# Rounding 37 weight pieces of the FFN and the last gate into high and low float32r parts, with three products per tile, in an eight-core hybrid decoder step

## The chip, the cores and the metric

The kernel is one launch on 8 cores of one Trainium2 chip. Every core runs the same program on its own 132 tokens (128 prompt positions and 4 decode tokens); nothing is exchanged between the cores. The metric is device time of the slowest core, in microseconds.

## The reference, cut to what matters

One decoder layer: an input projection, two mixing branches (mLSTM and forgetting attention), their merge, a SwiGLU FFN and a gated input embedding. The change touches the last part:

```
def ffn_and_ple(x, p, g_ffn, w_gu, w_down, g_ple, w_ple_gate, w_ple_proj):
    gu = rmsnorm(x, g_ffn) @ w_gu
    x = x + (jax.nn.silu(gu[..., :D_FF]) * gu[..., D_FF:]) @ w_down
    gate = jax.nn.sigmoid(rmsnorm(x, g_ple) @ w_ple_gate)
    return x + gate * (p.astype(x.dtype) @ w_ple_proj)
```

All of it is in float32; D_MODEL is 1024, D_FF is 2816 (22 tiles of 128), PLE_DIM is 256.

## The kernel before

**Pieces and units.** Weights come from HBM as pieces of 128x1024 float32 (512 KB), eight 128x128 tiles each, in one list, PIECES. UNITS is the list of output tiles: a unit sums the products of its tiles in one PSUM bank and is then read out by VectorE (`evac`). In the late part of the program each unit is 128 output features by the core's 132 tokens. The weight tile is the stationary operand and the activations are the moving one, 132 columns wide. The late units come in this order: `out` (8 units of 8 tiles), `pj` (8 units of 2 tiles, the embedding's projection), `g` and `u` in turn (22 each, 8 tiles, the two halves of w_gu), `dn` (8 units of 22 tiles; its 22 pieces run across unit borders) and `pg` (8 units of 8 tiles, the last gate).

**Two ways to multiply.** The early units (`fk`, `fv`, `mk`, `mv`) split both operands into a high part rounded to float32r and the rest (`wh`, `wl`, `xh`, `xl`) and sum three float32r products (lines 1312 and 1352). All late units use plain float32 products (`own_unit`, line 1299): one call in the code, which shows in the trace as two weight loads and two matmul records.

**What sets the order.** `_steps` writes one list, STEPS, that every engine walks through, doing its own part of each step, so each engine's order is fixed by hand. Units rotate through three PSUM banks: a unit's first matmul waits until the unit three before it was read out (`bank_wait`). Loads on SyncE's queue go into 11 rotating slots (`raw`), each as soon as its slot is free, which is after the last unit that read the piece in it.

**The late units on the other engines.** After an `out` or `dn` unit, VectorE adds the residual (line 1095), ScalarE multiplies by the norm's gain into `x5g` (line 907) and GpSimd sums the squares (lines 724 to 728); one small matmul (line 1591, `sum5` and `sum6`) and ScalarE (lines 788, 790) turn the sum into the norm's scale `rB5`. After `g`, VectorE scales (line 1103) and ScalarE applies SiLU (line 912); after `u`, VectorE scales and GpSimd multiplies into `hid` (line 764). After `pg`: scale (1108), sigmoid (917), product (1110), residual (1111), store.

Of the kernel before, what the change touches and what calls it, by code (L numbers as in the profile page):

```python
# [18 lines left out]
F32 = mybir.dt.float32  # L19
# [8 lines left out]
P = 128  # L28
# [104 lines left out]
FK = [PIECES.index(("fk", 0, part)) for part in range(2)]  # L133


def slot(p):
# [20 lines left out]
def _steps():  # L157
# [59 lines left out]
    for p in range(len(PIECES)):  # L217
        b = BEFORE[p]
        if b is None:
            free = -1 if p < LATE else (EARLY_END if slot(p) < NR + 4 else KV_END)  # L220
        elif b in ORDER:
            free = at[b]
        else:
# [40 lines left out]
def program(nc, a, o):  # L264

    ctx = ExitStack()
    with ctx:
# [106 lines left out]
        mB = take("mB", [P, HM, 3, TO])  # L374
        stx = take("stx", [P, HM, DM + 1])
        past_lf = take("past_lf", [HF, PAST])
        xres = take("xres", [P, KC, TO])
        E = take("E", [P, HM, P])
        E_s = take("E_s", [DS, HM, DS])
# [7 lines left out]
        top[0] = x_base  # L387
        hid = take("hid", [P, NFF, TO])
        assert top[0] <= h_end
        top[0] = x_end  # L390


# [43 lines left out]
        cnew_s = take("cnew_s", [P, HM, DM + 1])  # L436
        pj = take("pj", [P, KC, TO])
        praw = take("praw", [P, PC, TO])
        assert top[0] <= v_end, (top[0], v_end)
        top[0] = v_end  # L440

# [31 lines left out]
        class Own:  # L473
# [40 lines left out]
        t_done, x5g_done, acc5_done, ss5_mm, r5_done = (  # L514
            sem(n) for n in ("t_done", "x5g_done", "acc5_done", "ss5_mm", "r5_done"))
        silu_done, hid_done, gate_done, y_out_done = (sem(n) for n in ("silu_done", "hid_done", "gate_done", "y_out_done"))
        stored = sem("stored")


# [64 lines left out]
        def _(sp):  # L584
# [8 lines left out]
            def load(p):  # L593

                b = BEFORE[p]
                if b is None:
                    if p >= LATE:
                        sp.wait_ge(unit_mm, (EARLY_END if slot(p) < NR + 4 else KV_END) + 1)
                    elif slot(p) >= NL:
                        k = slot(p) - NL + 1  # L600
                        sp.wait_ge(x_lo, k)
                        sp.wait_ge(sq_done, k)
                        sp.wait_ge(xg_done, k)
                elif b in ORDER:
                    lo_wait(sp, b)
                else:
# [160 lines left out]
        def _(act):  # L767
# [17 lines left out]
            def rsqrt(n, *parts):  # L785
# [11 lines left out]
            for kind, i in STEPS:  # L797
# [14 lines left out]
                    nc.scalar.activation(xg[:, i], xraw[:, i, PW:], ACT.Identity, scale=gcol[:, i:i + 1]).then_inc(xg_done, 1)  # L812
                elif kind == "split":
                    split(i)
                elif kind == "normx":
                    act.wait_ge(sq_sum, KC)
                    nc.scalar.copy(sum_hi[:], sq_acc[:]).then_inc(sum_hi_done, 1)
# [66 lines left out]
                elif kind == "mnum":  # L884
                    act.wait_ge(h_done, 1)
                    nc.scalar.activation(qs[:], hb[:], ACT.Square).then_inc(hsq, 1)
                elif kind == "msum":
                    act.wait_ge(hss_mm, 1)
                    rsqrt(DM, *((b[:, 0:2 * TO], b[:, 0:2 * TO], hr) for b in (L0, L1)))
                elif kind == "sig":  # L890

                    out_wait(act, *(("ga", KC - 1), ("gb", KC // 2 - 1), ("gb", KC - 1))[i])
                    gates = z[:, (0, HM + KC, HM + KC + KC // 2)[i]:(HM + KC, HM + KC + KC // 2, HM + 2 * KC)[i]]
                    nc.scalar.activation(gates, gates, ACT.Sigmoid).then_inc(sig_done, 1)
                elif kind in ("norm5", "norm6"):
                    act.wait_ge(ss5_mm, 1 + (kind == "norm6"))
                    rsqrt(D, (SB[:, 0:TO], rB5[:], r5_done))
                    tables("silu_and_others" if kind == "norm5" else "sigmoid_and_others")
                elif kind == "unit":
                    what, c = UNITS[i][:2]  # L900
                    if what in ("out", "dn"):
                        n = c + (KC if what == "dn" else 0)
                        out_wait(act, what, c)
                        g = HM + n
                        if c == 0:
                            tables(LOGS)
                        nc.scalar.activation(x5g[:, c], xres[:, c], ACT.Identity, scale=gains[:, g:g + 1]).then_inc(x5g_done, 1)
                    elif what == "g":
                        out_wait(act, "g", c)
                        if c >= 2:  # L910
                            act.wait_ge(hid_done, c - 1)
                        nc.scalar.activation(zg[:, c % 2], zg[:, c % 2], ACT.Silu).then_inc(silu_done, 1)  # L912
                    elif what == "pg":
                        out_wait(act, "pg", c)
                        if c >= 2:
                            act.wait_ge(y_out_done, c - 1)
                        nc.scalar.activation(zu[:, c % 2], zg[:, c % 2], ACT.Sigmoid).then_inc(gate_done, 1)

        @block.vector
        def _(dve):  # L920
# [103 lines left out]
            def evac(n):  # L1024
# [68 lines left out]
                elif what in ("out", "dn"):  # L1093
                    dve.wait_ge(late2_in, 32)
                    nc.vector.tensor_tensor(xres[:, c], cols, xres[:, c], ALU.add).then_inc(unit_out, 1)  # L1095
                    dve.wait_ge(unit_out, n + 1)
                elif what == "pj":
                    nc.vector.tensor_copy(pj[:, c], cols).then_inc(unit_out, 1)
                elif what in ("g", "u"):
                    dve.wait_ge(r5_done, 1)  # L1100
                    if c >= 2:
                        dve.wait_ge(hid_done, c - 1)
                    nc.vector.tensor_tensor((zg if what == "g" else zu)[:, c % 2], cols, rB5[:], ALU.mult).then_inc(unit_out, 1)  # L1103
                elif what == "pg":
                    dve.wait_ge(r5_done, 2)
                    if c >= 2:
# [2 lines left out]
                    dve.wait_ge(gate_done, c + 1)  # L1109
                    own.step(nc.vector.tensor_tensor(zu[:, c % 2], zu[:, c % 2], pj[:, c], ALU.mult))  # L1110
                    nc.vector.tensor_tensor(yout[:, c], zu[:, c % 2], xres[:, c], ALU.add).then_inc(y_out_done, 1)

            for kind, i in STEPS:
                if kind == "first":
# [158 lines left out]
        def _(pe):  # L1273
# [15 lines left out]

            done_tiles = {}  # L1290

            def own_unit(n, tiles, x, ready=None, upto=None):
# [41 lines left out]
            def unit(n, upto=None):  # L1334
# [36 lines left out]
                    pe.wait_ge(late2_in, 32)  # L1371
                    own_unit(n, [(pieces[0], c % 4 * PLE + k * P) for k in range(PC)], praw)
                elif what in ("g", "u"):
                    own_unit(n, [(pieces[0], k * P) for k in range(KC)], x5g,
                             ready=lambda k: pe.wait_ge(x5g_done, k + 1) if (what, c) == ("g", 0) else None)
                elif what == "dn":
                    own_unit(n, [(DOWN + (c * NFF + k) // 8, (c * NFF + k) % 8 * P) for k in range(NFF)], hid,
                             ready=lambda k: pe.wait_ge(hid_done, k + 1) if c == 0 else None)
                elif what == "pg":
                    own_unit(n, [(pieces[0], k * P) for k in range(KC)], x5g,  # L1380
                             ready=lambda k: pe.wait_ge(x5g_done, KC + k + 1) if c == 0 else None)


            def normx():
# [302 lines left out]
```

## Time and profile before

| | us |
|---|---|
| median of 3 runs (504.13 to 505.04) | 504.57 |
| the profiled execution's own time | 506.69 |
| its span on the slowest core (core 3; the others 501.6 to 502.6) | 504.9 |
| TensorE matmul busy in that span | 495.2 (98%) |
| weight loads busy | 476.2 (94%) |
| VectorE / ScalarE / GpSimd busy | 198.9 / 118.4 / 49.5 |

All eight cores do the same work and end within 3.3 us of each other. "Busy" for TensorE counts any moment in which a matmul is in flight. Matmuls overlap, so a record's own length (276 ns for a float32 one of 132 columns) says little about its cost; the distance from one start to the next does. A weight load (LDWEIGHTS, shown as engine PEld) belongs to every matmul record. The trace shows float32 and float32r alike as f32; which one it is follows from the line: 1299, 1541 and 1591 are float32, while 1312, 1352, 1388, 1389 and 1455 to 1463 are float32r.

### The profile page before, as it was taken

The numbers are of one execution on the slowest core, as the hardware profiler recorded it, in microseconds if no ns is written. First come the engines' busy times: TensorE is split into PE (matmuls) and PEld (weight loads), VectorE is DVE, ScalarE is ACT, GpSimd is POOL, SyncE is SP. The second block draws the span as 40 slices with busy tenths as digits, with TensorE's granted clock in tenths as the row PEclk, the third lists the DMA queues.
The fourth block names the chain that finished last, engine by engine and source line by source line (L and its number), as shares of the span: only waits on it lengthen the run. The fifth ranks groups of instructions, "written<-read, shape, count | busy, mean of one in ns | idle before, by whom it ended". The sixth has DMA issues, their size and how long they took to land.

```text
span 504.9 us, 9386 instructions; the slowest of 8 cores (501.6 to 504.9 us)
## 1 busy us (share of the span) xinstructions
PE 495.2 (98%) x3996; PEld 476.2 (94%) x3996; DVE 198.9 (39%) x452; ACT 118.4 (23%) x185; POOL 49.5 (10%) x89
## 2 busy tenths in 40 slices
PE   7999999999999999999999999999999999999996
PEld 7999989999999989999899986999999999999996
DVE  2874336555964644444434451334221111100005
ACT  4944335222104223112210111301220000010021
POOL 2000101010100100100003300000401111111210
PEclk9899999999999999999999999999999999999999
DMA  7990222012034522223503999657998988988931
GB/s 205 318 313 10 83 84 83 23 27 79 3 103 109 147 64 62 84 64 80 214 1 117 301 329 358 200 170 252 303 317 293 300 291 290 297 290 285 296 123 45
DMA packets 27545, 88.59 MB, mean 175 GB/s; under 512 B 4688, under 2 KB 6236, under 8 KB 27504
## 3 DMA queue, kind: packets, MB, share of 16 engines
q1 hardware_dynamic: 26928, 85.88, 52.8%
q0 software_dynamic: 576, 2.11, 1.4%
q8 instruction: 32, 0.52, 0.4%
q14 instruction: 9, 0.07, 0.1%
HBM read 84.23 MB, written 1.65 MB: 170 GB/s over the span
## 4 chain that ended last, share of the span: by engine, by line
PE 62%; issue 2%; ACT 1%; DVE 1%; ACTq 0%
PE unit_bank L1299 41%; PE unit_bank L1352 10%; PE small_bank L1483 2%; PE turn_pair L1470 1%; PE small_bank L1493 1%; PE unit_bank L1360 1%; PE turn_pair L1519 1%; ACT lg L862 1%; DVE ry L1194 0%; PE logit_pair L1455 0%; ACT kB L858 0%; PE turn_pair L1541 0%; PE small_bank L1541 0%; PE logit_pair L1461 0%; PE logit_pair L1566 0%
## 5 line engine op out<-in xcount | busy, mean ns | idle before, releaser
L1352 PE MATMUL unit_bank<-wh,xh 128*128 128x256 f32 (+1 forms) x384 | 110.4, 288 | 0.0
L1352 PE MATMUL unit_bank<-wh,xl 128*128 128x256 f32 (+1 forms) x384 | 108.3, 282 | 0.0
L1352 PE MATMUL unit_bank<-wl,xh 128*128 128x256 f32 (+1 forms) x384 | 108.3, 282 | 0.0
L1299 PE MATMUL unit_bank<-x5g,raw 128*128 128x132 f32 x752 | 85.9, 276 | 0.0
L1299 PEld LDWEIGHTS unit_bank<-x5g,raw 128*128 128x128 f32 x752 | 85.2, 190 | 0.0
L1352 PEld LDWEIGHTS unit_bank<-wh,xh 128*128 128x128 f32 x384 | 72.4, 189 | 0.1
L1352 PEld LDWEIGHTS unit_bank<-wl,xh 128*128 128x128 f32 x384 | 72.3, 188 | 0.0
L1352 PEld LDWEIGHTS unit_bank<-wh,xl 128*128 128x128 f32 x384 | 72.3, 188 | 0.0
L1299 PEld LDWEIGHTS unit_bank<-xg,raw 128*128 128x128 f32 x304 | 35.8, 190 | 4.7 <-issue 2.8
L1299 PE MATMUL unit_bank<-xg,raw 128*128 128x132 f32 x304 | 39.4, 282 | 0.0
L1299 PE MATMUL unit_bank<-hid,raw 128*128 128x132 f32 x320 | 36.5, 276 | 0.0
L1299 PEld LDWEIGHTS unit_bank<-hid,raw 128*128 128x128 f32 x320 | 36.2, 190 | 0.0
L716 POOL TENSOR_TENSOR wl<-raw,wh 128x1024 fp32r<-128x1024 f32 (+1 forms) x6 | 14.6, 2434 | 184.8 <-ACT wh L783 184.8
L1312 PE MATMUL unit_bank<-xh,wh 128*128 128x344 f32 (+1 forms) x72 | 24.1, 335 | 2.9 <-ACT xh L808 2.4
L1095 DVE TENSOR_TENSOR xres<-unit_bank,xres 128x132 f32<-128x132 f32 x16 | 4.7, 295 | 49.1 <-PE unit_bank L1299 49.1
L1312 PE MATMUL unit_bank<-xh,wl 128*128 128x344 f32 (+1 forms) x72 | 23.4, 326 | 0.0
L912 ACT ACTIVATE zg<-zg 128x132 f32<-128x132 f32 x22 | 6.9, 314 | 69.2 <-DVE zg L1103 69.2
L1312 PE MATMUL unit_bank<-xl,wh 128*128 128x344 f32 (+1 forms) x72 | 20.5, 320 | 0.0
L783 ACT CAST wh<-raw 128x1024 fp32r<-128x1024 f32 (+2 forms) x16 | 16.1, 1041 | 16.7 <-PE unit_bank L1360 15.4
L1103 DVE TENSOR_TENSOR zg<-unit_bank,rB 128x132 f32<-128x132 f32 x22 | 6.5, 296 | 33.3 <-PE unit_bank L1299 33.3
L1103 DVE TENSOR_TENSOR zu<-unit_bank,rB 128x132 f32<-128x132 f32 x22 | 6.5, 296 | 33.1 <-PE unit_bank L1299 33.1
L1123 DVE TENSOR_TENSOR wl<-raw,wh 128x1024 fp32r<-128x1024 f32 (+2 forms) x10 | 16.0, 1601 | 4.7 <-ACT wh L783 4.6
(339 smaller groups left out, 714.3 us busy)
## 6 DMA issues: line engine op xcount, KB each, us to landing
raw<-in_stream SPq DMA_DIRECT2D x115, 512.0 KB, 5.3
raw_last<-in_stream SPq DMA_DIRECT2D x10, 512.0 KB, 4.7
xraw<-in_xT SPq DMA_DIRECT2D x8, 514.0 KB, 12.3
oraw<-in_stream SPq DMA_DIRECT2D x8, 512.0 KB, 9.2
nF<-scratch_fb SPq DMA_DIRECT2D x8, 512.0 KB, 3.6
raw<-in_w_fg SPq DMA_DIRECT2D x2, 544.0 KB, 3.4
kA<-kA SPq DMA_DIRECT2D x4, 256.0 KB, 2.9
kB<-kB SPq DMA_DIRECT2D x4, 224.0 KB, 2.7
```

The costliest lines, as they stand in the source:

```text
L716: nc.gpsimd.tensor_tensor(wl[ORDER[p] % NW][:, 0:w], raw[slot(p)][:, 0:w], wh[ORDER[p] % NW][:, 0:w].bitcast(F32), ALU.subtract).then_inc( ...
L783: nc.scalar.copy(wh[ORDER[p] % NW][:, lo:w], raw[slot(p)][:, lo:w]).then_inc(w_hi, 1)
L862: nc.scalar.activation(lg[:], lg[:], ACT.Exp, bias=nb[:, i % 2:i % 2 + 1]).then_inc(exp_done, 1)
L912: nc.scalar.activation(zg[:, c % 2], zg[:, c % 2], ACT.Silu).then_inc(silu_done, 1)
L1103: nc.vector.tensor_tensor((zg if what == "g" else zu)[:, c % 2], cols, rB5[:], ALU.mult).then_inc(unit_out, 1)
L1123: nc.vector.tensor_tensor(wl[ORDER[i] % NW][:, lo:w], raw[slot(i)][:, lo:w], wh[ORDER[i] % NW][:, lo:w].bitcast(F32), ALU.subtract).then_i ...
L1299: ins = nc.tensor.matmul(bank(n)[:, 0:TO], whole(p)[:, first:first + P], x[:, k], start=k == 0, stop=k == len(tiles) - 1)
L1312: ins = nc.tensor.matmul(bank(n)[:, 0:hi - lo], s, m[:, k, lo:hi], start=k == 0 and j == 0, stop=k == KC - 1 and j == 2)
L1352: ins = nc.tensor.matmul(bank(n)[:, 0:w], s, m[:, cols], start=k == 0 and j == 0, stop=k == KC - 1 and j == 2)
L1360: ins = nc.tensor.matmul(bank(n)[0:SW, 0:w], x_dec[:, k], m[:, cols], start=k == 0 and j == 0, stop=k == KC - 1 and j == 1)
L1470: ins = nc.tensor.transpose(TP[:, j * P:(j + 1) * P], lg[:, j * P:(j + 1) * P], ident[:])
L1483: ins = nc.tensor.matmul(SB[:, 0:P], V[:, j, i // 2].rearrange("p s d -> p (s d)")[:, first:first + P], pT[:, j * P:(j + 1) * P], start=j ...
```

## The change

Of the late weights, 37 pieces go through the rounding that the early ones have: all 22 `g` pieces, the 11 `dn` pieces of even number and the 4 `pg` pieces of odd number, so 296 tiles of 8 per piece. A new step, `round`, makes `ph` on ScalarE (a copy to float32r) and `pl` on VectorE (the difference), in three rotating pairs of buffers; its place in STEPS is behind a unit that ends a few microseconds before the piece is used. The activations get parts too: `x5h` (ScalarE) and `x5l` (VectorE) of `x5g`, `hid_h` (ScalarE) and `hid_l` (VectorE) of `hid`. For a rounded tile `own_unit` issues three products, high by high, low by high, high by low, in place of the one float32 product. A slot of `raw` is then free once the piece is rounded, not once it is used.

```
+ROUNDED = [n for n, p in enumerate(PIECES) if p[0] == "g" or p[0] == "dn" and p[1] % 2 == 0 or p[0] == "pg" and p[1] % 2 == 1]
+NP = 3
+def _rounded_after(p):
+    kind, c = PIECES[p]
+    if kind == "g":
+        return UNIT[(("out", KC - 2), ("pj", KC // 2 - 1))[c]] if c < 2 else UNIT["g", c - 2]
+    if kind == "dn":
+        return UNIT["u", NFF - 3 + c // 2] if c <= 4 else UNIT["dn", c * 8 // NFF - 2]
+    return UNIT["dn", KC - 2 + c // 2] if c <= 3 else UNIT["pg", c - 4]
...
+    for p in reversed(ROUNDED):
+        stream.setdefault(ROUNDED_AT[p], []).insert(0, ("round", p))
...
+            def hid_high(n):
+                act.wait_ge(hid_done, n + 1)
+                nc.scalar.copy(hid_h[:, n], hid[:, n]).then_inc(hid_h_done, 1)
...
+                elif kind == "round":
+                    n = ROUNDED.index(i)
+                    raw_wait(act, i)
+                    if n >= NP:
+                        used_wait(act, ROUNDED[n - NP])
...
+                    nc.scalar.copy(ph[n % NP][:], raw[slot(i)][:, 0:D]).then_inc(piece_hi, 1)
...
                         nc.scalar.activation(x5g[:, c], xres[:, c], ACT.Identity, scale=gains[:, g:g + 1]).then_inc(x5g_done, 1)
+                        nc.scalar.activation(x5h[:, c], xres[:, c], ACT.Identity, scale=gains[:, g:g + 1]).then_inc(x5h_done, 1)
...
+                        if c:
+                            hid_high(c - 1)
...
                     dve.wait_ge(unit_out, n + 1)
+                    for low in ([c - 1] if c else []) + ([c] if c == KC - 1 else []):
+                        dve.wait_ge(x5h_done, (KC if what == "dn" else 0) + low + 1)
+                        nc.vector.tensor_tensor(x5l[:, low], x5g[:, low], x5h[:, low].bitcast(F32), ALU.subtract).then_inc(x5l_done, 1)
...
+                elif kind == "round":
+                    n = ROUNDED.index(i)
+                    dve.wait_ge(piece_hi, n + 1)
+                    nc.vector.tensor_tensor(pl[n % NP][:], raw[slot(i)][:, 0:D], ph[n % NP][:].bitcast(F32), ALU.subtract).then_inc(piece_lo, 1)
...
-                    ins = nc.tensor.matmul(bank(n)[:, 0:TO], whole(p)[:, first:first + P], x[:, k], start=k == 0, stop=k == len(tiles) - 1)
+                    if p in ROUNDED_AT:
+                        (hi, lo), (xhi, xlo), last = rounded(p), parts, k == len(tiles) - 1
+                        nc.tensor.matmul(bank(n)[:, 0:TO], hi[:, first:first + P], xhi[:, k], start=k == 0, stop=False)
+                        nc.tensor.matmul(bank(n)[:, 0:TO], lo[:, first:first + P], xhi[:, k], start=False, stop=False)
+                        ins = nc.tensor.matmul(bank(n)[:, 0:TO], hi[:, first:first + P], xlo[:, k], start=False, stop=last)
+                    else:
+                        ins = nc.tensor.matmul(bank(n)[:, 0:TO], whole(p)[:, first:first + P], x[:, k], start=k == 0, stop=k == len(tiles) - 1)
```

How the order changes in two places. On TensorE, at the first `g` unit, right behind the small matmul of the norm's sum (`sum5`), before:

```order
L1591 MATMUL small_bank<-acc_146,ones 128x132 [waits cn_done,acc5_done]
L1299 MATMUL unit_bank<-x5g,raw_97 128x132 [waits w_in5,x5g_done,unit_out]
L1299 MATMUL unit_bank<-x5g,raw_97 128x132 [waits x5g_done] x7
L1299 MATMUL unit_bank<-x5g,raw_98 128x132 [waits w_in6,unit_out]
```

And in the changed kernel, the same place:

```order
L1676 MATMUL small_bank<-acc_150,ones 128x132 [waits cn_done,acc5_done]
L1380 MATMUL unit_bank<-x5h,ph_178 128x132 [waits piece_lo,x5l_done,unit_out]
L1381 MATMUL unit_bank<-x5h,pl_181 128x132
L1382 MATMUL unit_bank<-x5l,ph_178 128x132
L1380 MATMUL unit_bank<-x5h,ph_178 128x132 [waits x5l_done]
L1381 MATMUL unit_bank<-x5h,pl_181 128x132
```

Each float32 call became three float32r calls of the same 132 columns, and the unit now waits for `x5l` and `piece_lo` where it waited for `x5g` and the load.

On VectorE, from the last `out` units (`xres`) through the `pj` units to the first `g` unit (`zg`), before:

```order
L1095 TENSOR_TENSOR xres<-unit_bank,xres 128x132 [waits late2_in,unit_mm]
L1095 TENSOR_TENSOR xres<-unit_bank,xres 128x132 [waits late2_in,unit_mm,unit_out] x7
L1098 COPY pj<-unit_bank 128x132 [waits unit_mm,unit_out]
L1098 COPY pj<-unit_bank 128x132 [waits unit_mm] x7
```

And in the changed kernel, from the seventh of the eight `out` units on:

```order
L1148 TENSOR_TENSOR xres<-unit_bank,xres 128x132 [waits late2_in,unit_mm]
L1152 TENSOR_TENSOR x5l<-x5g,x5h 128x132 [waits x5h_done,unit_out]
L1192 TENSOR_TENSOR pl_181<-raw_97,ph_178 128x1024 [waits piece_hi]
L1148 TENSOR_TENSOR xres<-unit_bank,xres 128x132 [waits late2_in,unit_mm]
L1152 TENSOR_TENSOR x5l<-x5g,x5h 128x132 [waits x5h_done,unit_out]
L1152 TENSOR_TENSOR x5l<-x5g,x5h 128x132 [waits x5h_done]
L1154 COPY pj<-unit_bank 128x132 [waits unit_mm] x4
L1192 TENSOR_TENSOR pl_182<-raw_99,ph_179 128x1024 [waits piece_hi]
L1154 COPY pj<-unit_bank 128x132 [waits unit_mm] x4
L1159 TENSOR_TENSOR zg<-unit_bank,rB_151 128x132 [waits r5_done,unit_mm]
```

The difference of the first `g` piece stands ahead of the last `out` unit's read-out, and that of the second in the middle of the `pj` units' read-outs; the last two `x5l` stand ahead of the first `pj` read-out.

## Rows read from the trace of the kernel before

**Rows 1.** Busy time in one stretch: us, busy by engine (records), PE clock, DMA share, GB/s.

```profile
367.56:489.96 122.40, 122.40 (x1091) 122.40 (x1090) 15.49 (x53) 13.34 (x34) 16.69 (x37) 1.00 0.86 284
```

**Rows 2.** The chain that ended last, its end: start us, us, what, records.

```profile
367.34 0.23 PE small_bank L1591 x2
367.56 122.40 PE unit_bank L1299 x1088
...
490.19 10.81 PE unit_bank L1299 x96
...
502.03 0.30 DVE yout L1111
```

**Rows 3.** Timeline at line 1541, moving operand of 8 columns: start us, us, what.

```profile
327.70 0.53 PEld L1541 LDWEIGHTS turn_pair<-pT,kvg 128*128 128x128 f32 x4
327.81 0.51 PE L1541 MATMUL turn_pair<-pT,kvg 128*128 128x8 f32 x4
...
328.14 0.42 PEld L1299 LDWEIGHTS unit_bank<-xg,raw 128*128 128x128 f32 x3
```

**Rows 4.** Timeline of PE and of its loads, float32r of 4 columns.

```profile
39.57 0.17 PE L1388 MATMUL turn_pair<-sum_hi,ones 128*128 128x4 f32 x1
...
39.57 0.19 PEld L1389 LDWEIGHTS turn_pair<-sum_lo,ones 128*128 128x128 f32 x1
39.68 0.98 PEld L1299 LDWEIGHTS unit_bank<-xg,oraw 128*128 128x128 f32 x8
```

**Rows 5.** Timeline of PE, float32r of 340 and of 256 columns.

```profile
60.67 0.32 PE L1312 MATMUL unit_bank<-xh,wh 128*128 128x340 f32 x1
...
64.23 0.32 PE L1312 MATMUL unit_bank<-xl,wh 128*128 128x340 f32 x1
...
170.74 0.28 PE L1352 MATMUL unit_bank<-wh,xl 128*128 128x256 f32 x1
...
173.22 0.28 PE L1352 MATMUL unit_bank<-wh,xl 128*128 128x256 f32 x1
```

**Rows 6.** Timeline of PE, one float32r matmul of 128 columns and the next.

```profile
170.32 0.22 PE L1463 MATMUL logit_pair<-kB_own,q 128*128 128x128 f32 x1
170.38 0.23 PE L1464 MATMUL logit_pair<-maskb,identb 128*128 128x128 bf16 x1
```

**Rows 7.** Weight loads of two lines: ns min/median/max, first and last start, form.

```profile
L1463 PEld LDWEIGHTS logit_pair<-kB_own,q x4: 188/188/188, 170.1 to 258.0; 128*128 128x128 f32 x4
...
L1464 PEld LDWEIGHTS logit_pair<-maskb,identb x8: 95/96/98, 155.6 to 258.2; 128*128 128x128 bf16 x8
```

**Rows 8.** Timeline of ACT, DVE and POOL, the early pieces' rounding.

```profile
133.87 2.00 ACT L783 CAST wh<-raw 128x1024 fp32r<-128x1024 f32 x2 [14.45 <-PE unit_bank L1360]
...
137.46 1.21 DVE L1123 TENSOR_TENSOR wl<-raw,wh 128x1024 fp32r<-128x1024 f32 x1
163.90 2.56 DVE L1123 TENSOR_TENSOR wl<-raw,wh 128x1024 fp32r<-128x1024 f32 x1 [0.84 <-ACT wh L783]
...
162.99 2.39 POOL L716 TENSOR_TENSOR wl<-raw,wh 128x1024 fp32r<-128x1024 f32 x1 [25.60 <-ACT wh L783]
```

**Rows 9.** Timeline of DVE, ACT and PE around the last out and the pj units.

```profile
362.03 0.29 DVE L1095 TENSOR_TENSOR xres<-unit_bank,xres 128x132 f32<-128x132 f32 x1 [1.51 <-PE unit_bank L1299]
363.83 0.29 DVE L1095 TENSOR_TENSOR xres<-unit_bank,xres 128x132 f32<-128x132 f32 x1 [1.50 <-PE unit_bank L1299]
...
362.36 0.41 ACT L907 ACTIVATE x5g<-xres,gains 128x132 f32<-128x132 f32 x1 [1.39 <-DVE xres L1095]
...
369.73 0.31 ACT L912 ACTIVATE zg<-zg 128x132 f32<-128x132 f32 x1 [0.17 <-DVE zg L1103]
...
363.57 3.76 PE L1299 MATMUL unit_bank<-praw,raw 128*128 128x132 f32 x32
```

**Rows 10.** Timeline of ACT in the last stage.

```profile
492.19 0.31 ACT L917 ACTIVATE zu<-zg 128x132 f32<-128x132 f32 x1
493.40 0.32 ACT L917 ACTIVATE zu<-zg 128x132 f32<-128x132 f32 x1 [0.90 <-DVE zg L1108]
```

More of the change, by code:

```diff
@@ L133 @@
 FK = [PIECES.index(("fk", 0, part)) for part in range(2)]
+ROUNDED = [n for n, p in enumerate(PIECES) if p[0] == "g" or p[0] == "dn" and p[1] % 2 == 0 or p[0] == "pg" and p[1] % 2 == 1]
[7 more added lines that the diff above has]
+    return UNIT["dn", KC - 2 + c // 2] if c <= 3 else UNIT["pg", c - 4]
+ROUNDED_AT = {p: _rounded_after(p) for p in ROUNDED}
+assert sorted(ROUNDED_AT.values()) == list(ROUNDED_AT.values())
 def slot(p):
@@ L222, in _steps @@
             free = at[b]
+        elif b in ROUNDED_AT:
+            free = ROUNDED_AT[b]
         else:
@@ L376, in program @@
         past_lf = take("past_lf", [HF, PAST])
+        xres_base = top[0]
         xres = take("xres", [P, KC, TO])
@@ L389, in program @@
         assert top[0] <= h_end
+        x5h = take("x5h", [P, KC, TO], F32R)
+        x5l = take("x5l", [P, KC, TO], F32R)
+        hid_l = take("hid_l", [P, NFF, TO], F32R)
+        assert top[0] <= xres_base
+        top[0] = x_end - NFF * TO * 4
+        assert top[0] >= xres_base + KC * TO * 4
+        hid_h = take("hid_h", [P, NFF, TO], F32R)
         top[0] = x_end
@@ L438, in program @@
         praw = take("praw", [P, PC, TO])
+        ph, pl = ([take(f"{name}{i}", [P, D], F32R) for i in range(NP)] for name in ("ph", "pl"))
         assert top[0] <= v_end, (top[0], v_end)
@@ L516, in program @@
         silu_done, hid_done, gate_done, y_out_done = (sem(n) for n in ("silu_done", "hid_done", "gate_done", "y_out_done"))
+        piece_hi, piece_lo, x5h_done, x5l_done, hid_h_done, hid_l_done = (
+            sem(n) for n in ("piece_hi", "piece_lo", "x5h_done", "x5l_done", "hid_h_done", "hid_l_done"))
         stored = sem("stored")
@@ L605, in load @@
                     lo_wait(sp, b)
+                elif b in ROUNDED_AT:
+                    sp.wait_ge(piece_lo, ROUNDED.index(b) + 1)
                 else:
@@ L912, in _ @@
                         nc.scalar.activation(zg[:, c % 2], zg[:, c % 2], ACT.Silu).then_inc(silu_done, 1)
+                        if c:
+                            hid_high(c - 1)
+                    elif (what, c) == ("u", NFF - 1):
+                        hid_high(c)
                     elif what == "pg":
@@ L1103, in evac @@
                     nc.vector.tensor_tensor((zg if what == "g" else zu)[:, c % 2], cols, rB5[:], ALU.mult).then_inc(unit_out, 1)
+                    if what == "u" and c:
+                        hid_low(c - 1)
+                        if c == NFF - 1:
+                            hid_low(c)
                 elif what == "pg":
@@ L1111, in evac, with hid_low @@
                     nc.vector.tensor_tensor(yout[:, c], zu[:, c % 2], xres[:, c], ALU.add).then_inc(y_out_done, 1)
+            def hid_low(n):
+                dve.wait_ge(hid_h_done, n + 1)
+                nc.vector.tensor_tensor(hid_l[:, n], hid[:, n], hid_h[:, n].bitcast(F32), ALU.subtract).then_inc(hid_l_done, 1)
             for kind, i in STEPS:
@@ L1290, in _, with rounded, own_unit @@
             done_tiles = {}
-            def own_unit(n, tiles, x, ready=None, upto=None):
+            last_rounded = [-1]
+            def rounded(p):
+                i = ROUNDED.index(p)
+                if i > last_rounded[0]:
+                    pe.wait_ge(piece_lo, i + 1)
+                    last_rounded[0] = i
+                return ph[i % NP], pl[i % NP]
+            def own_unit(n, tiles, x, ready=None, upto=None, parts=None):
                 begin, end = done_tiles.get(n, 0), upto or len(tiles)
@@ L1373, in unit @@
                 elif what in ("g", "u"):
-                    own_unit(n, [(pieces[0], k * P) for k in range(KC)], x5g,
-                             ready=lambda k: pe.wait_ge(x5g_done, k + 1) if (what, c) == ("g", 0) else None)
+                    own_unit(n, [(pieces[0], k * P) for k in range(KC)], x5g, parts=(x5h, x5l),
+                             ready=lambda k: pe.wait_ge(x5l_done, k + 1) if (what, c) == ("g", 0) else None)
                 elif what == "dn":
-                    own_unit(n, [(DOWN + (c * NFF + k) // 8, (c * NFF + k) % 8 * P) for k in range(NFF)], hid,
-                             ready=lambda k: pe.wait_ge(hid_done, k + 1) if c == 0 else None)
+                    own_unit(n, [(DOWN + (c * NFF + k) // 8, (c * NFF + k) % 8 * P) for k in range(NFF)], hid, parts=(hid_h, hid_l),
+                             ready=lambda k: (pe.wait_ge(hid_l_done if k < 8 or k >= 16 else hid_done, k + 1)) if c == 0 else None)
                 elif what == "pg":
-                    own_unit(n, [(pieces[0], k * P) for k in range(KC)], x5g,
-                             ready=lambda k: pe.wait_ge(x5g_done, KC + k + 1) if c == 0 else None)
+                    own_unit(n, [(pieces[0], k * P) for k in range(KC)], x5g, parts=(x5h, x5l),
+                             ready=lambda k: pe.wait_ge((x5g_done, x5l_done)[c], KC + k + 1) if c < 2 else None)
             def normx():
```

3 lines of the change are left out of this document (added).

## The prediction

> **What bounds the kernel now.** I read the chain that ended last first. Its last 135 us are TensorE at line 1299 almost alone: 1088 records in 122.40 us without a gap, then 96 in 10.81 us, then the read-out of the last unit [rows 2]. That is 122.40 / 1088 = 112.5 ns from record to record, and a float32 tile is two records, 225 ns. The busy times of the same stretch say what is not the bound: VectorE works 15.5 us of 122.4, ScalarE 13.3, the DMA engines are 86% occupied, and TensorE's granted clock is 1.00, the level of 2.4 GHz [rows 1]. So the late part is priced by records times 112.5 ns, and the question is what a record of the new kind costs.
>
> I then looked for what makes 112.5 ns. Two things could: streaming 132 columns, or loading 128x128 weights. Line 1541 tells them apart, since its moving operand has only 8 columns. Its four loads start at 327.70 and the load behind them at 328.14, so 0.44 / 4 = 110 ns for each, though there is next to nothing to stream [rows 3]. A 128x128 load of four-byte weights therefore holds the load path for 110 to 112.5 ns, whatever is streamed. The same holds for float32r: behind its matmul of 4 columns the next load starts at 39.68, after one at 39.57, again 110 ns [rows 4].
>
> Last, the streaming price of float32r. From 60.67 to 64.23 there are 23 starts of 340 columns, 155 ns each; from 170.74 to 173.22 there are 21 of 256 columns, 118 ns each [rows 5]. The slope is 37 / 84 = 0.44 ns for a column, so 132 columns would stream in about 118 - 124 x 0.44 = 63 ns. A float32r matmul of 128 columns whose successor starts 60 ns later, with its weights already there, agrees [rows 6]. So for a narrow float32r matmul the stream is short and the load is not.
>
> **The change, part by part.**
>
> 1. *TensorE.* 37 pieces of 8 tiles are 296 tiles. Each drops two float32 records (2 x 112.5 = 225 ns) and gets three float32r records. Each of the three has its own 128x128 weights to load, the high part twice. The price of one does not show in the trace at 132 columns, so it is bounded: below by 107 ns of load (0.43 / 4, as the starts are given to 0.01 us) [rows 3], above by the 118 ns of the 256-column float32r record [rows 5], since fewer columns can hardly take longer. I take 112.5, the spacing of the present stream, which the 8-column loads match: three are 337.5 ns. The tile gets 112.5 ns longer, and 296 x 112.5 ns = **33.3 us**, all of it on the path, as TensorE has no gap there. The ends are 296 x (321 - 225) = 28.4 us and 296 x (354 - 225) = 38.2 us.
>
>  The Trainium skill, "TensorE: Matmul & The Clock Gate", section "LDWEIGHTS (loading the stationary operand)", puts a load at columns / 1.2, 107 ns for 128 columns. By that estimate the three records take 320 ns and this term is 28.1 us; the trace's 110 to 112.5 ns lie a little above it.
>
> 2. *Rounding 37 pieces.* A copy to float32r of 128x1024 takes 1.00 us on ScalarE (two in 2.00), the difference 1.21 us on VectorE, and 2.56 us where GpSimd subtracts at the same time (162.99 to 165.38) [rows 8]. In the `g`/`u` pairs this is hidden: a pair takes TensorE 8 x (337.5 + 225) = 4.5 us. VectorE's round trip is read-out 0.29, SiLU 0.31, `hid_h` about 0.4 (as `x5g`, 0.41), copy 1.00, difference 1.21, read-out of `u` 0.29, `hid_l` 0.29 [rows 8, 9], together 3.8 us. In `dn`, 22 tiles with half of them rounded take 6.2 us for one or two roundings. I cost these at nothing; the cover is 0.7 us in a pair.
>
> 3. *The `out`/`pj` border.* Here the cover is thin, as a `pj` unit is only four records, 0.45 us (32 records in 3.6 us from 363.57) [rows 9]. The first difference stands ahead of the last `out` read-out. `out` 6 is read out from 362.03, `x5g` starts at 362.36 and takes 0.41, `x5h` as long, to 363.2; the copy ends at 364.2, the difference at 365.4. The last read-out, at 363.83 before [rows 9], then ends at 365.7, and `pj` 2, which needs that bank, starts 1.3 us late. `x5g`, `x5h` and `x5l` of the last tile take until 366.9, and only then VectorE reads `pj` 0 to 3 (0.3 each, to 368.1). The second difference runs to 369.3, `pj` 4 is read out by 369.6, and `pj` 7, which waits for its bank, ends at 370.1 instead of 363.57 + 3.6 = 367.2. So the first `g` unit starts **3.0 us** later. Ends: 1 us if the copy and difference start sooner than I count, and 5.7 if both differences take 2.56 us because GpSimd sums squares beside them.
>
> 4. *The last stage.* Four rounded `pg` units add 32 x 112.5 ns = 3.6 us to TensorE, already counted: its end at 501.00 becomes 504.6 and the last output 502.33 becomes 505.9 [rows 2], in the old stage's clock. VectorE's line is about as long: a unit takes it 1.21 us from sigmoid to sigmoid, the first sigmoid, at 492.19 before [rows 10], comes 0.9 later, and the differences for `pg` 5 and 7, with their copies, put some 1.6 us each between units: 492.2 + 0.9 + 8 x 1.21 + 2 x 1.6 = 506.0. I add **0.2 us**; ends 0 and 2.
>
> 5. *Loads.* Their number and order are unchanged, and rounded pieces free their slots sooner. Spread over a longer stage, 86% occupation [rows 1] falls. Nothing is added.
>
> The sum is 33.3 + 3.0 + 0.2 = 36.5 us. The profiled execution's own time was 506.69 (span 504.9), so it would become 543.2; that execution lies 2.1 above the median of the runs, 504.57, to which the same sum gives 541.1. I predict **541 us**.
>
> **The rivals.**
>
> *The products run at streaming price (faster).* If float32r weights arrived quickly, or were hidden, the three records would cost 3 x 63 = 189 ns against 225. That takes off 296 x 36 ns = 10.7 us, and with 3.2 us from points 3 and 4 it ends at 497. It decides at 75 ns for a record: below that three beat two. For it speaks that the one 128-column float32r matmul takes 60 ns [rows 6], but its weights were loaded beneath a longer one. Against it: a float32r load takes 188 ns from issue to end and a bf16 one 96 [rows 7], so float32r doesn't load the short way, and the spacing at 4 columns is 110 [rows 4]. Chance 6%.
>
> The Trainium skill has a rule for this on the same page, section "Weight-path perf modes — Fast Weight Load (FWL) and DoubleRow": with 128 weights and a type that is not FP32, weights load fast. Taken literally float32r would qualify; the 188 against 96 ns say that it doesn't here.
>
> *The record costs as much as the wide one.* At 118 ns the first term is 38.2 and the time 504.6 + 38.2 + 3.2 = 546. For it: float32r records show no spacing below 118 in a long run. Against it: that value lies on the line of its own columns. Chance 12%.
>
> *VectorE becomes the bound of the pairs.* If every difference took 2.56 us as beside GpSimd, the round trip of point 2 would be 5.2 us against 4.5, and 22 pairs would add 15 us: 556. It decides at a difference of 1.9 us. Against it: GpSimd works only 16.69 of 122.40 us there [rows 1]. Chance 4%.
>
> That the change would not do what it says is ruled out by the order of the instructions: three calls stand where one stood.
>
> **How the numbers follow.** The forecast (113 ns a record, both borders as counted) has 78%, the rivals 6, 12 and 4%. The range reaches from the lower end of point 1 with the smallest borders, 504.6 + 28.4 + 1 = 534, put at 533, to 38.2 with most of the larger border stall, 504.6 + 38.2 + 6 = 549, put at 550. Both slower neighbours up to that lie inside; the fast products and most of the VectorE case lie outside, some 10%, and I leave a further 5 for what I have not seen. Faster by over 0.2% (1 us, what a measurement here can tell from none): 0.06. Within it: 0.01, as that would need a record of 75 ns by chance. Slower: 0.93.
>
> **What would show it.** TensorE should have 296 more records, with a rounded record every 110 to 113 ns, a `g` unit of 2.7 us beside a `u` unit of 1.8, and still no gap inside the pairs. Between `out` and the first `g` unit there should be some 3 us of TensorE idle, ended by VectorE's read-outs. A record at 60 to 75 ns would make the prediction wrong in sign; gaps before `g` units ended by VectorE or `piece_lo` would mean that the rounding is not hidden; one at 118 would only move the time to 546.

## The result, and the profile after

The changed kernel took 540.87 us against 504.81 (medians of four alternating runs of each on one chip). The ratio is 1.0705, with a 95% interval of 1.0678 to 1.0732. One of the four runs on each side was disturbed (542.27 and 583.31 us); comparisons here and below leave such runs out, which leaves e2 and e5 one run each. The median of the other three is 504.57 before and 540.86 after, and a fifth run of the changed kernel took 539.40. The profiled execution took 540.86 us, with a span of 539.1 on core 0 and 536.2 to 537.7 on the others.

From the page of the changed kernel: busy time, share of the span and instructions of two engines, then groups of instructions (busy us, mean ns of one, idle time before them).

```profile
PE 529.0 (98%) x4292; PEld 509.2 (94%) x4292; DVE 251.6 (47%) x527; ACT 162.3 (30%) x260; POOL 50.9 (9%) x89
...
L1192 DVE TENSOR_TENSOR pl<-raw,ph 128x1024 fp32r<-128x1024 f32 x33 | 40.9, 1242 | 41.2 <-ACT ph L862 41.2
...
L1384 PEld LDWEIGHTS unit_bank<-x5g,raw 128*128 128x128 f32 x384 | 45.1, 190 | 0.0
...
L1382 PEld LDWEIGHTS unit_bank<-x5l,ph 128*128 128x128 f32 x208 | 39.9, 192 | 0.0
```

TensorE has 4292 records, 296 more than the 3996 of before. From issue to end a float32r load takes 192 ns and a float32 one 190. The differences on VectorE take 1242 ns, near the 1.21 us that one takes alone in [rows 8].

The price of a record is in the timeline of PE on core 0, at the first `g` unit and the `u` unit behind it (start us, us, what, idle time before it).

```profile
369.16 0.28 PE L1381 MATMUL unit_bank<-x5h,pl 128*128 128x132 f32 x1
...
371.62 0.27 PE L1382 MATMUL unit_bank<-x5l,ph 128*128 128x132 f32 x1
371.73 2.02 PE L1384 MATMUL unit_bank<-x5g,raw 128*128 128x132 f32 x16
```

From 369.16 to 371.62 there are 22 steps: 111.8 ns from one rounded product to the next, just under the 112.5 ns of the float32 stream in [rows 2]. The `u` unit starts 0.11 us behind the last of them, and no row shows an idle time. The windows of the same core tell that this goes on (us, busy PE, PEld, DVE, ACT and POOL with records, granted clock, DMA share, GB/s).

```profile
359.87:369.04 9.17, 7.57 (x51) 7.18 (x49) 5.67 (x14) 3.27 (x6) 1.96 (x4) 0.81 0.99 301
369.04:467.60 98.56, 98.56 (x883) 98.56 (x882) 42.51 (x86) 33.63 (x68) 9.79 (x21) 1.00 0.72 240
```

In the second stretch, which holds all 22 `g`/`u` pairs, PE is busy for all of 98.56 us, VectorE for 42.51. DMA's share is 0.72, where it was 0.86 [rows 1]. The first stretch is the border between `out` and the first `g` unit; there PE is not always busy, and its granted clock is 0.81, a mean between its two levels, 2.4 GHz (1.00) and 1.2 (0.50). The PE timeline of core 5 shows this border without that fall.

```profile
359.61 1.06 PE L1384 MATMUL unit_bank<-praw,raw 128*128 128x132 f32 x8
361.50 0.72 PE L1384 MATMUL unit_bank<-praw,raw 128*128 128x132 f32 x4 [0.83 <-DVE xres L1148]
363.00 2.07 PE L1384 MATMUL unit_bank<-praw,raw 128*128 128x132 f32 x16 [0.78 <-DVE pj L1154]
365.44 0.72 PE L1384 MATMUL unit_bank<-praw,raw 128*128 128x132 f32 x4 [0.37 <-DVE pj L1154]
365.99 0.39 PE L1676 MATMUL small_bank<-acc,ones 128*128 128x132 f32 x2
```

The same 32 records that took 3.6 us [rows 9] now take 6.38, from 359.61 to 365.99: three waits, each ended by a read-out of VectorE. VectorE's own timeline (core 0, whose border begins 1.86 us later) says why the read-outs are late.

```profile
361.87 1.23 DVE L1192 TENSOR_TENSOR pl<-raw,ph 128x1024 fp32r<-128x1024 f32 x1 [1.37 <-ACT ph L862]
363.01 0.29 DVE L1148 TENSOR_TENSOR xres<-unit_bank,xres 128x132 f32<-128x132 f32 x1
...
364.06 0.52 DVE L1152 TENSOR_TENSOR x5l<-x5g,x5h 128x132 fp32r<-128x132 f32 x1 [0.44 <-ACT x5h L956]
364.51 0.69 DVE L1154 COPY pj<-unit_bank 128x132 f32<-128x132 f32 x3
...
365.92 1.22 DVE L1192 TENSOR_TENSOR pl<-raw,ph 128x1024 fp32r<-128x1024 f32 x1
...
376.41 0.29 DVE L1159 TENSOR_TENSOR zg<-unit_bank,rB 128x132 f32<-128x132 f32 x1 [1.44 <-PE unit_bank L1382]
378.22 1.23 DVE L1192 TENSOR_TENSOR pl<-raw,ph 128x1024 fp32r<-128x1024 f32 x1 [1.52 <-ACT ph L862]
...
379.57 0.28 DVE L1176 TENSOR_TENSOR hid_l<-hid,hid_h 128x132 fp32r<-128x132 f32 x1
380.89 0.30 DVE L1159 TENSOR_TENSOR zg<-unit_bank,rB 128x132 f32<-128x132 f32 x1 [1.04 <-PE unit_bank L1382]
```

The first difference runs until the last `out` read-out, and the last two `x5l`, the second behind ScalarE's `x5h`, run ahead of the first `pj` read-out. The second difference (365.92) stands ahead of the fifth `pj` read-out. The rows from 376.41 are a pair: VectorE's round from one `zg` through the difference to `hid_l` lasts until 379.85, and then VectorE waits 1.04 us for TensorE. The chain that ended last finishes like this (start us, us, what).

```profile
371.89 1.85 PE unit_bank L1384 x16
376.37 1.85 PE unit_bank L1384 x16
...
535.08 0.13 PE unit_bank L1382
...
536.24 0.29 DVE yout L1171
```

A pair takes 4.48 us (371.89 to 376.37), and the chain is TensorE's until the last product of the last `pg` unit.

### The profile page after: what moved, and what is told of

It reads as the page before. It is cut to its first block, busy times and chain, and to the rows that moved or that the text cites. A ratio compares the mean times of both kernels' runs of the same rounds, so it can differ in the third digit from the quotient of the medians.

```text
span 539.1 us, 10177 instructions; the slowest of 8 cores (536.2 to 539.1 us)
## 1 busy us (share of the span) xinstructions
PE 529.0 (98%) x4292; PEld 509.2 (94%) x4292; DVE 251.6 (47%) x527; ACT 162.3 (30%) x260; POOL 50.9 (9%) x89
## 4 chain that ended last, share of the span: by engine, by line
PE 64%; issue 3%; ACT 2%; DVE 2%; ACTq 0%; DVEq 0%
PE unit_bank L1384 26%; PE unit_bank L1437 9%; PE unit_bank L1381 6%; PE unit_bank L1382 6%; PE unit_bank L1380 6%; PE small_bank L1568 2%; PE turn_pair L1555 1%; PE small_bank L1578 1%; PE unit_bank L1445 1%; PE turn_pair L1604 1%; ACT lg L910 1%; DVE ry L1263 0%; PE logit_pair L1540 0%; ACT kB L906 0%; PE small_bank L1626 0%
## 5 line engine op out<-in xcount | busy, mean ns | idle before, releaser
L1192 DVE TENSOR_TENSOR pl<-raw,ph 128x1024 fp32r<-128x1024 f32 x33 | 40.9, 1242 | 41.2 <-ACT ph L862 41.2
L1380 PE MATMUL unit_bank<-x5h,ph 128*128 128x132 f32 x208 | 58.2, 280 | 0.0
L1381 PE MATMUL unit_bank<-x5h,pl 128*128 128x132 f32 x208 | 57.3, 275 | 0.0
L1382 PE MATMUL unit_bank<-x5l,ph 128*128 128x132 f32 x208 | 57.0, 274 | 0.0
L1384 PE MATMUL unit_bank<-x5g,raw 128*128 128x132 f32 x384 | 48.3, 279 | 0.0
L1384 PEld LDWEIGHTS unit_bank<-x5g,raw 128*128 128x128 f32 x384 | 45.1, 190 | 0.0
L1382 PEld LDWEIGHTS unit_bank<-x5l,ph 128*128 128x128 f32 x208 | 39.9, 192 | 0.0
L1380 PEld LDWEIGHTS unit_bank<-x5h,ph 128*128 128x128 f32 x208 | 39.9, 192 | 0.0
L1381 PEld LDWEIGHTS unit_bank<-x5h,pl 128*128 128x128 f32 x208 | 39.9, 192 | 0.0
L862 ACT CAST ph<-raw 128x1024 fp32r<-128x1024 f32 x33 | 34.0, 1037 | 0.0
```

Of the source, the lines that this page charges most:

```text
L862: nc.scalar.copy(ph[n % NP][:], raw[slot(i)][:, 0:D]).then_inc(piece_hi, 1)
L1192: nc.vector.tensor_tensor(pl[n % NP][:], raw[slot(i)][:, 0:D], ph[n % NP][:].bitcast(F32), ALU.subtract).then_inc(piece_lo, 1)
L1380: nc.tensor.matmul(bank(n)[:, 0:TO], hi[:, first:first + P], xhi[:, k], start=k == 0, stop=False)
L1381: nc.tensor.matmul(bank(n)[:, 0:TO], lo[:, first:first + P], xhi[:, k], start=False, stop=False)
L1382: ins = nc.tensor.matmul(bank(n)[:, 0:TO], hi[:, first:first + P], xlo[:, k], start=False, stop=last)
```

## The experiments

The theory is the prediction's: a rounded product costs one 128x128 load of four-byte weights, some 112 ns whatever is streamed; a tile pays three such loads where it paid two; and the two differences at the `out`/`pj` border cost some 3 us more. The first rival is that columns or the order of operands set the price, so that it would be cheaper in another form. The second is that the rounding itself, on VectorE, takes a part of the time. e1 to e4 ran on one chip beside the kernel before, which took 506.3 us there (median), and e5 to e8 on another, where it took 505.3.

### What is a record paid for: halves, order, width, type

**e1_halves** splits the second product of a `g` tile into two of 66 columns with the same weights: the same columns, one more load.

```
+for a, b in ((0, TO // 2), (TO // 2, TO)) if UNITS[n][0] == "g" else ((0, TO),):
+    nc.tensor.matmul(bank(n)[:, a:b], lo[:, first:first + P], xhi[:, k, a:b], start=False, stop=False)
-nc.tensor.matmul(bank(n)[:, 0:TO], lo[:, first:first + P], xhi[:, k], start=False, stop=False)
```

> In the g units the second product (low by high) is issued as two of 66 columns each with the same weights: 176 records more, no column more. If a narrow float32r record costs its own weight load (111.6 ns, whatever it streams), the time rises by 176 x 111.6 ns = 19.6 us to 560.5. If the 111.6 ns were the streaming of 132 columns at half rate with the load hidden, two halves cost what the whole did and the time stays at 540.9.

It took 564.14 and 566.84 us, 4 and 6 more than expected, and the ratio to before was 1.1165 (1.1105 to 1.1224). The spans of the first were 556.5 to 562.3 us. The longer cores lost time to a lower granted clock inside the `g`/`u` pairs (last section). The shortest, core 2, whose clock stayed at 1.00 there, lies 20.3 us over the shortest of the changed kernel, 536.2; 176 tiles by 111.6 ns are 19.6. The PE timeline of core 1 shows one tile.

```profile
402.00 0.28 PE L1380 MATMUL unit_bank<-x5h,ph 128*128 128x132 f32 x1
402.11 0.36 PE L1382 MATMUL unit_bank<-x5h,pl 128*128 128x66 f32 x2
402.30 0.31 PE L1383 MATMUL unit_bank<-x5l,ph 128*128 128x132 f32 x1
402.45 0.28 PE L1380 MATMUL unit_bank<-x5h,ph 128*128 128x132 f32 x1
```

From 402.00 to the next tile's 402.45, and on to 402.89, is 0.446 us a tile, or 111.6 ns for each of four records. Halving the columns saved nothing, and one more record with its load cost as much as a whole one. The price is not the columns.

**e2_order** puts the two products with the high weights next to each other, so that the second could keep what is already loaded.

```
-nc.tensor.matmul(bank(n)[:, 0:TO], lo[:, first:first + P], xhi[:, k], start=False, stop=False)
-ins = nc.tensor.matmul(bank(n)[:, 0:TO], hi[:, first:first + P], xlo[:, k], start=False, stop=last)
+nc.tensor.matmul(bank(n)[:, 0:TO], hi[:, first:first + P], xlo[:, k], start=False, stop=False)
+ins = nc.tensor.matmul(bank(n)[:, 0:TO], lo[:, first:first + P], xhi[:, k], start=False, stop=last)
```

> The two products with the high part stand next to each other, so the same 128x128 weights are asked for twice in a row. If every record loads its weights again: no change, 540.9, 4292 records. If a load of weights that are already there is skipped, the second record costs only its 63 ns of columns: 296 x 48 ns = 14 us less, 527.

It took 540.54 us, with spans of 536.5 to 538.8: no change. Timeline of PE on core 5, one tile:

```profile
402.07 0.27 PE L1380 MATMUL unit_bank<-x5h,ph 128*128 128x132 f32 x1
402.18 0.27 PE L1381 MATMUL unit_bank<-x5l,ph 128*128 128x132 f32 x1
402.29 0.28 PE L1382 MATMUL unit_bank<-x5h,pl 128*128 128x132 f32 x1
```

The second record with `ph` costs 0.11 us like the others, and 4292 loads stand beside the 4292 records. The same weights twice in a row are loaded twice.

**e5_wide** therefore uses a load for more columns: the activations' parts lie side by side, one product of the high weights with 264 columns gives both sums, and the low weights take 132. Two loads a tile instead of three, in `g` and `pg`; the read-out adds the halves. The rounding of the first two `g` pieces is moved as in e8 below, the others behind `u` units.

```
+x5w = take("x5w", [P, KC, 2, TO], F32R)
+x5h, x5l = x5w[:, :, 0], x5w[:, :, 1]
...
+nc.tensor.matmul(bank(n)[:, 0:2 * TO], hi[:, first:first + P], x5w[:, k].rearrange("p j t -> p (j t)"), start=k == 0, stop=False)
+ins = nc.tensor.matmul(bank(n)[:, 0:TO], lo[:, first:first + P], xhi[:, k], start=False, stop=last)
```

> In the g and pg units the high weights meet the high and the low activations in one matmul of 264 columns, into two column ranges of the bank that VectorE adds at the read-out: two weight loads per tile in place of three, the same columns. The first pieces are rounded after out 4 and pj 7 and the later g pieces after a u unit, so that VectorE does not bind. If the weight load is the price: a tile of these 208 costs 112 + 122 = 234 ns instead of 335, 21 us less, and with the border moved about 2 more: 518. If columns are the price: no change from the tiles, 539.

It took 523.07 us, with spans of 518.4 to 521.2. Timeline of PE:

```profile
400.69 0.33 PE L1391 MATMUL unit_bank<-x5w,ph 128*128 128x264 f32 x1
...
402.09 0.33 PE L1391 MATMUL unit_bank<-x5w,ph 128*128 128x264 f32 x1
```

Six tiles from 400.69 to 402.09 are 0.233 us each, against 0.335 for three records, and 17.8 us came off the median span. The time is some 5 us longer than expected all the same. Of these, 2.4 lie in the last stage, where the `pg` read-out now takes three VectorE instructions: from the first sigmoid to the last output it takes 15.15 us on core 0 (501.88 to 517.03), against 12.72 in the changed kernel (523.81 to 536.53). Another 3.3 us are what the 32 tiles of the four `pg` pieces were to save (32 × 0.102): TensorE now waits for VectorE's read-outs in this stage (0.3, 0.7 and 0.7 us on core 0), so shorter tiles save nothing there.

**e6_bf16** changes only the type of the parts, weights and activations, from float32r to bf16. They keep fewer bits, so less of the float32 value is left in the two parts.

```
-ph, pl = ([take(f"{name}{i}", [P, D], F32R) for i in range(NP)] for name in ("ph", "pl"))
+ph, pl = ([take(f"{name}{i}", [P, D], BF16) for i in range(NP)] for name in ("ph", "pl"))
...
```

> All parts (ph, pl, x5h, x5l, hid_h, hid_l) are bfloat16, nothing else is changed; the split then keeps fewer bits than float32r. If the price of a record is its four-byte weight load, a bfloat16 record falls to its columns, 55 to 60 ns, a rounded tile to about 175 ns, 50 under a float32 tile: TensorE alone would need 15 us less than before. The pair of g and u then takes TensorE 3.2 us, less than VectorE's round trip of 3.4, so VectorE's line or the loads bind: 495 to 502, faster than before by 0.5 to 2%. If a record costs about 112 ns whatever the type: 541.

It took 499.17 us, ratio 0.9877 (0.9842 to 0.9913). Timelines of PE and of its loads:

```profile
400.74 0.22 PE L1380 MATMUL unit_bank<-x5h,ph 128*128 128x132 bf16 x1
...
402.06 0.22 PE L1382 MATMUL unit_bank<-x5l,ph 128*128 128x132 bf16 x1
...
400.74 0.10 PEld L1381 LDWEIGHTS unit_bank<-x5h,pl 128*128 128x128 bf16 x1
```

The 23 steps from 400.74 to 402.06 are 57.4 ns each, and a load takes 0.10 us. The same three products of the same 132 columns cost 172 ns a tile where float32r's cost 335 and float32 225. But now the pairs have another bound, as the chain that ended last shows:

```profile
416.54 0.29 DVE zu L1159
...
417.68 1.05 ACT ph L862
418.75 0.06 DVE pl L1192
...
419.89 0.29 DVE zu L1159
```

The pair, 3.35 us, is one round of VectorE and ScalarE through copy and difference, and TensorE isn't in it. VectorE's line binds the pairs, as the third rival had it, but for another reason: the products got shorter, while the difference still takes 1.2 us.

### The rounding by itself

**e3_rounding_alone** keeps every copy, difference and wait, and uses the float32 product for all tiles (the raw slots are held until their last use again). It computes what the kernel before does, and the rounded parts besides.

```
 if p in ROUNDED_AT:
-    (hi, lo), (xhi, xlo), last = rounded(p), parts, k == len(tiles) - 1
...
-else:
-    ins = nc.tensor.matmul(bank(n)[:, 0:TO], whole(p)[:, first:first + P], x[:, k], start=k == 0, stop=k == len(tiles) - 1)
+    rounded(p)
+ins = nc.tensor.matmul(bank(n)[:, 0:TO], whole(p)[:, first:first + P], x[:, k], start=k == 0, stop=k == len(tiles) - 1)
```

> All rounding stays, with its waits (piece_lo, x5l, hid_l) and its buffers, but TensorE multiplies the float32 piece as before, and a slot is freed by its use again; the rounded parts are used by no product. If rounding is hidden everywhere but at the out/pj border: 504.6 + 2.8 = 507.4, up to 1 more where the clock falls at the border, 3996 records. If rounding itself made most of the loss: near 540.

It took 511.92 us (median), ratio 1.0101 (1.0070 to 1.0131). The shortest span is 507.0 (core 7), where that of before was 501.2 to 501.4 in its runs on that chip: 5.7 us more, and the expectation counted only half of it. The end of the chain on core 7:

```profile
367.31 122.40 PE unit_bank L1376 x1088
...
491.94 0.32 ACT zu L966
...
497.32 1.04 ACT ph L858
...
504.16 0.29 DVE yout L1167
```

The border from the first `pj` record to the sum's matmul took 6.37 us here (360.55 to 366.92), 2.77 more than the 3.6 of [rows 9], with the waits of the changed kernel. Then the 1088 records take 122.40 us, to the hundredth those of [rows 2]: in the pairs the rounding is hidden even at 3.6 us a pair. Another 2.4 us, with the border 5.1 of the 5.7, are in the last stage. From the first sigmoid (491.94) to the end (504.45) it takes 12.51 us, where it took 10.14 before (492.19 [rows 10] to 502.33 [rows 2]). Twice a copy (as at 497.32) and a difference stand in the line of VectorE and ScalarE, and this line is what the stage now lasts.

**e4_early** rounds the first two `g` pieces behind the fourth and the sixth `out` unit.

```
-return UNIT[(("out", KC - 2), ("pj", KC // 2 - 1))[c]] if c < 2 else UNIT["g", c - 2]
+return UNIT[(("out", 3), ("out", 5))[c]] if c < 2 else UNIT["g", c - 2]
```

> The first two g pieces are rounded after out 3 and out 5 in place of out 6 and pj 3, nothing else. If the border's stall is the order of the read-outs on VectorE: TensorE goes through the pj units in 3.6 us again, the time falls by 2.8 us, and by up to 1 more where the clock fell there: 537 to 538. If the stall only moves to the out units or to the wait for the first piece: 540 to 541.

It took 540.11 us, ratio 1.0673 (1.0636 to 1.0709), spans 534.7 to 537.8. That missed. The timeline of ACT on core 0 shows why: the pieces aren't there yet.

```profile
356.31 1.04 ACT L862 CAST ph<-raw 128x1024 fp32r<-128x1024 f32 x1 [1.00 <-DMA raw<-in_stream]
```

ScalarE waits for the load here, and 0.39 us for the next one, and `x5g` and VectorE's read-outs queue behind it. On four cores the border still took 5.4 to 6.2 us, on one 4.9, and on the other three, where no load was late, 4.6.

**e8_border** moves them less: behind `out` 4, and behind the last `pj` unit.

```
+return UNIT[(("out", 4), ("pj", KC - 1))[c]] if c < 2 else UNIT["g", c - 2]
```

> The changed kernel with its first two g pieces rounded after out 4 and pj 7. The load of the first has landed by then and the second stands behind all pj read-outs. The border's 2.8 us should fall to some 0.5 (x5l of the last out tile still stands ahead of the first pj read-out): 538.6, below e4. If it stays at 540 to 541, the border's stall is not the place of the roundings.

On all eight cores the border took 4.40 us. Timeline of PE, core 0:

```profile
359.73 1.51 PE L1384 MATMUL unit_bank<-praw,raw 128*128 128x132 f32 x12
361.78 2.52 PE L1384 MATMUL unit_bank<-praw,raw 128*128 128x132 f32 x20 [0.53 <-DVE pj L1154]
364.13 0.39 PE L1676 MATMUL small_bank<-acc,ones 128*128 128x132 f32 x2
```

One wait of 0.53 us is left, 0.8 us over before instead of 2.78, and spans went from 536.2–539.1 to 534.2–536.3. The times hardly tell it: 538.12, 540.00 and 540.83 us, ratio 1.0694 (1.0654 to 1.0733), as the later two runs had a core of 538 or 539. So the border's 2 us are shown in the trace, and not in the comparison of times.

**e7_bf16_moved** joins the bf16 parts, the border of e8, and rounding behind `u` units, so that copy and difference leave the round that bound e6.

```
+return UNIT[(("out", 4), ("pj", KC - 1))[c]] if c < 2 else UNIT["u", c - 2]
```

> As the bfloat16 kernel, with the rounding moved off VectorE's round trip: first two pieces after out 4 and pj 7, later g pieces after u units. If VectorE's round trip bound the pairs there, they fall to TensorE's 3.2 us: 504.6 - 15 + 1 = 491, and less of a gain if the loads cannot bring 1 MB in 3.2 us (they would need 328 GB/s; at 300 a pair takes 3.5 us and the time is 497).

Its runs took 495.81, 496.10 and 501.45 us, ratio 0.9867 (0.9766 to 0.9968): shorter than both kernels, if by less than expected. The chain that ended last:

```profile
384.44 1.85 PE unit_bank L1384 x16
387.68 1.85 PE unit_bank L1384 x16
...
479.09 0.32 ACT zu L970
...
491.31 0.30 DVE yout L1171
```

A pair is 3.23 us and TensorE's again. Its 16 float32 and 24 bf16 records by 112.5 and 57.4 ns are 3.18. The spans, 491.9 to 494.3, are some 9 us shorter than those of before: 22 pairs gain 22 × (3.60 − 3.23) = 8.1, eleven `dn` pieces 88 × (225 − 172) ns = 4.7; the border takes back 0.8, and the last stage 2.4: together 9.6 (the last stage is 12.52 us from the first sigmoid at 479.09 to 491.61, as in e3).

## Why the prediction held, point by point, and where it was off

*The sum* was 36.5 us on 504.57. Measured: 540.86 − 504.57 = 36.3, or 35.6 if the fifth run is counted.

*1. TensorE, 33.3 us.* The norm's sum on core 0, before the change:

```profile
363.97 0.39 PE L1591 MATMUL small_bank<-acc,ones 128*128 128x132 f32 x2
```

From there to the end of the span core 0 took 137.7 us (to 501.7). Now it takes 170.2 (368.87 to 539.1), 32.5 us more, or 110 ns for each of the 296 tiles where 112.5 were counted. The record is 111.8 ns and not 112.5: three times 0.7 are 2.1 of the 2.5 ns that a tile came out shorter. That the load is the price, and not the columns, is seen from four sides: half the columns cost the same (e1), twice the columns on one load cost less than two loads (e5), the same weights are loaded again (e2), and a type with a load half as long costs half (e6). Each record in these runs has a load of its own, so none of them separates the load from some other fixed cost of a four-byte record. Against such a cost speaks [rows 6], where the record behind a float32r one of 128 columns starts after 60 ns; that next record is bf16, with a short load.

The Trainium skill's "TensorE: Matmul & The Clock Gate", section "LDWEIGHTS (loading the stationary operand)", puts a load at columns / 1.2, by estimate 107 ns; the records measured 111.8. The Trainium skill, same page, section "Weight-path perf modes — Fast Weight Load (FWL) and DoubleRow", has fast loads for types other than FP32, reading weights 32 bits at a time with no win for fp32. Float32r, of four bytes, loads here as float32 does (192 and 190 ns), and bf16 in half the time (0.10 us).

*2. Rounding in the pairs, nothing.* VectorE's round is 3.44 us (376.41 to 379.85) where 3.8 were counted, under a pair of 4.48 (4.5 counted). e3 shows it without the longer units: 122.40 us, unchanged.

*3. The border, 3.0 us.* It was 2.78 on six cores: 0.99 until `pj` 2 starts (1.3 counted; the first eight records end at 360.51 in core 5's rows, and the next starts at 361.50) and 1.79 behind it (1.7 counted). The two differences took 1.23 and 1.22 us on core 0, so the larger stall, with 2.56 each, did not occur. On cores 0 and 6 it was 3.80, because the clock fell there, which the prediction did not have. e3 gives 2.77 for the same waits without the three products, and e8 takes 2.0 of it away by moving two steps.

*4. The last stage, 0.2 us.* It is 0: TensorE ends at 535.2, and the last output 1.3 us behind it, as before (501.00 to 502.33 [rows 2]). That the two lines are about equally long, as the prediction had it, is seen in e3: without the lengthened `pg` units VectorE and ScalarE take 12.51 us from the first sigmoid; with them the stage takes 12.72.

*5. Loads, nothing.* No wait for a load is in the pairs; the share fell from 0.86 to 0.72.

Points 1, 3 and 4 together measured 32.5 + 2.8 = 35.3 us, 1.2 less than the sum. The last 1 us to 36.3 goes with the slowest core, which in the profiled execution is one of the two whose clock fell (3.80 − 2.78 = 1.0); for the other runs no trace shows it. So the mechanism held term by term, but that the time came out within 0.3 us of the 541.1 worked out is partly luck: terms a little too large made up for a fall of the clock that was not counted.

Of the rivals, the streaming price did not occur for float32r; it is what bf16 pays, 57.4 ns against the 63 worked out for it, and there the sign of the change is the one that this rival gave. The record at 118 ns did not occur. VectorE as the bound of the pairs did not occur here; it appeared in e6, when TensorE needed less. My later expectations were worse than the prediction: e3 missed the last stage, which then cost e7 and, with a longer read-out, e5; e4 missed the loads, and e1 the clock.

## What to carry to other kernels

Price a matmul of four-byte weights with a narrow moving operand by its weight load, and count loads, not products: splitting a float32 tile in three float32r products here made three loads of two. Find the price in the trace at a matmul that streams next to nothing, and see whether the type's load is the long or the short one before choosing it. Where rounding is added on other engines, look at the places where units are short (a border, a last stage), and not at their busy share: differences of 1.2 us on VectorE were free in the pairs, beside units of 1.8 us and more, and two of them with their copies cost 2.0 of the border's 2.8 us, beside units of 0.45 (e8).

## What the runs showed that I had not expected

The clock fell on two of eight cores at the border. The granted clock over 358 to 370 us was 0.86 on cores 0 and 6, and 1.00 on the others (windows of core 6, then of core 5):

```profile
358.00:370.00 12.00, 10.40 (x76) 10.01 (x74) 5.97 (x15) 5.18 (x9) 2.05 (x5) 0.86 0.91 268
...
358.00:370.00 12.00, 10.03 (x84) 9.44 (x84) 6.07 (x16) 5.82 (x11) 1.95 (x4) 1.00 0.96 288
```

On both, TensorE waited the same 0.8 and 0.8 us just before. On core 0 the next 20 records then took 4.02 us to the sum's matmul (364.85 to 368.87), where core 5's took 2.99 with one more wait (363.00 to 365.99). Cores 0 and 6 paid 1.0 us for it, and the others nothing. Why these two, I can't say. In e1, e2, e3 and e6, which have the same border, it took over 7 us on two, one, one and two cores, not the same ones. In e5, e7 and e8, with one wait of 0.53 us there, no core's clock fell.

In e1 the clock fell also where TensorE never waits. These are the windows of core 1, then of core 2:

```profile
368.00:500.00 132.00, 132.00 (x1137) 132.00 (x1136) 44.91 (x90) 36.90 (x74) 10.65 (x23) 0.96 0.57 195
...
368.00:500.00 132.00, 132.00 (x1182) 132.00 (x1181) 47.81 (x95) 39.50 (x76) 11.68 (x25) 1.00 0.58 202
```

Six of its eight cores have 0.96 to 0.99 there, and core 1 got 45 records fewer done in the same time. In the changed kernel the clock is 1.00 on all cores from 374 to 480 us. So the halves cost more here than their loads; why, the runs do not show.

Weights that are already loaded are loaded again for the next matmul (e2: 0.11 us a record, 4292 loads).

A change between float32 and bf16 products costs something: 3.23 us a pair against the 3.18 of its records, 0.05 us for two changes (e7).
